# Unread products in eight forms on TensorE ahead of the recurrent layer

**Profile.** One profiled execution on the slowest core, in us unless ns is written; L12 is line 12 of the kernel. 1 busy time (PEld: TensorE's weight loads), 2 busy tenths in 40 slices (PEclk: granted clock), 3 DMA queues, 4 the chain that ended last, 5 costly groups with the idle time before them and its releaser, 6 DMA issues.

```text
span 1301.6 us, 25179 instructions
## 1 busy us (share of the span) xinstructions
PE 1294.9 (99%) x10754; PEld 762.7 (59%) x10754; DVE 644.9 (50%) x1457; ACT 285.9 (22%) x431; POOL 86.9 (7%) x115
## 2 busy tenths in 40 slices
PE   9999999999999999999999999999999999999998
PEld 5778888888997344444444444444444444444444
DVE  5988666666887344233433533423343353342435
ACT  4864344444693000010010010001001001000102
POOL 3301111111002110000000000000000000000100
PEclk9999999999999999999999999999999999999999
DMA  8735555556469999999999999999999999999992
GB/s 313 257 127 171 188 186 189 192 193 210 139 247 380 347 413 404 421 409 413 420 406 416 419 420 406 418 420 405 402 420 413 403 418 420 410 415 420 420 411 111
DMA packets 124823, 442.31 MB, mean 340 GB/s; under 512 B 7362, under 2 KB 18452, under 8 KB 110132
## 3 DMA queue, kind: packets, MB, share of 16 engines
q1 hardware_dynamic: 120096, 424.96, 82.8%
q0 software_dynamic: 4560, 15.85, 3.4%
q10 hardware_dynamic: 68, 0.02, 0.0%
HBM read 430.84 MB, written 9.57 MB: 338 GB/s over the span
## 4 chain that ended last, share of the span: by engine, by line
PE 98%; DMA 1%; ACT 0%; DVE 0%; SPq 0%; issue 0%
PE psum L1744 67%; PE psum L465 9%; PE psum L466 9%; PE psum L467 9%; PE psum L1249 1%; PE psum L1750 1%; DMA raw<-in_mla_w_in 1%; PE psum L1395 0%; PE psum L1404 0%; PE psum L1422 0%; PE psum L1696 0%; PE psum L1379 0%; PE psum L1509 0%; PE psum L1394 0%; ACT res L958 0%; PE psum L481 0%
## 5 line engine op out<-in xcount | busy, mean ns | idle before, releaser
L1744 PE MATMUL psum<-raw_more,hT 128*32 128x512 f32 x1656 | 535.7, 592 | 0.0
L1744 PE MATMUL psum<-raw,hT 128*32 128x512 f32 x1032 | 334.9, 592 | 0.0
L1744 PE MATMUL psum<-raw_more,xg_odd 128*32 128x512 f32 x1680 | 245.4, 592 | 0.0
L1744 PE MATMUL psum<-raw_more,xg 128*32 128x512 f32 x1704 | 241.8, 592 | 0.1
L1744 PEld LDWEIGHTS psum<-raw_more,hT 128*32 128x32 f32 x1656 | 146.9, 109 | 115.5 <-issue 114.5
L2556 DVE STREAM_TRANSPOSE hT<-hid 32x128 f32<-32x128 f32 x672 | 203.0, 302 | 10.3
L2546 DVE SCALAR_TENSOR_TENSOR hid<-hid,psum 96x512 f32<-96x512 f32 x55 | 37.5, 683 | 303.8 <-PE psum L1744 303.1
L1193 ACT ACTIVATE hid<-psum 96x1024 f32<-96x1024 f32 (+1 forms) x32 | 29.3, 915 | 663.7 <-PE psum L1744 475.3
L1744 PE MATMUL psum<-raw,xg_odd 128*32 128x512 f32 x1008 | 147.7, 592 | 0.0
L1744 PE MATMUL psum<-raw,xg 128*32 128x512 f32 x984 | 144.2, 592 | 0.0
L2533 DVE SCALAR_TENSOR_TENSOR hid<-hid,psum 96x1024 f32<-96x1024 f32 (+1 forms) x32 | 34.7, 1083 | 202.3 <-ACT hid L1193 202.3
(11 more groups left out here) (380 smaller groups left out, 1356.9 us busy)
## 6 DMA issues: line engine op xcount, KB each, us to landing
raw_more<-in_moe_w_gate SPq DMA_DIRECT2D x71, 1024.0 KB, 18.9
raw_more<-in_moe_w_up SPq DMA_DIRECT2D x70, 1024.0 KB, 18.8
raw_more<-in_moe_w_down SPq DMA_DIRECT2D x69, 1024.0 KB, 18.8
raw<-in_moe_w_down SPq DMA_DIRECT2D x43, 1024.0 KB, 18.8
raw<-in_moe_w_up SPq DMA_DIRECT2D x42, 1024.0 KB, 19.1
raw<-in_moe_w_gate SPq DMA_DIRECT2D x41, 1024.0 KB, 19.0
raw<-in_ffn_w_gate SPq DMA_DIRECT2D x14, 1024.0 KB, 5.1
raw<-in_ffn_w_up SPq DMA_DIRECT2D x14, 1024.0 KB, 5.1
```

The source lines that it names most:

```text
L1744: return pe.matmul(psum[rows_q, bank, cols], stationary, moving, start=start, stop=stop, tile_position=(0, rows_q.start), skip_group_check ...
```

**Old kernel.**

- median of 3 runs: 1303.78 us
- span of the profiled execution: 1301.6 us
- granted TensorE clock, mean: 1.000
- TensorE (PE) busy: 1294.9 us, 99%
- weight loads (PEld) busy: 762.7 us, 59%
- VectorE (DVE) busy: 644.9 us, 50%
- ScalarE (ACT) busy: 285.9 us, 22%
- DMA over the span: 340 GB/s

**Task.**

```python
h = h + swiglu(hn, ffn_w_gate[k], ffn_w_up[k], ffn_w_down[k])     # layer 0, width 3584
...
hn = rmsnorm(h, norm_mix[i])                                      # layer 1
gate_br, x_br = jnp.split(hn @ w_in, 2, axis=-1)
xc = causal_conv(x_br) + conv_b
r, i_g = sigmoid(xc @ w_a + b_a), sigmoid(xc @ w_x + b_x)          # by head
a = jnp.exp(-8 * r * softplus(-lam))
hs = associative_scan(combine, (a, sqrt(1 - a * a) * i_g * xc))
h = h + (hs * gelu(gate_br)) @ w_out
...
h = h + moe_swiglu(rmsnorm(h, norm_ffn[i]), ...)                   # 8 experts
```

**Patch.** Between the last feed-forward step and the first transposes of the recurrent layer TensorE gets 33 products that write PSUM banks 2 and 3 and that nothing reads. Their operands are the hidden activations of the last step, which are in SBUF already, and a tile of zeros. No semaphore is added, and no other engine's instructions change.

```diff
             ffn_step(STEPS - 1, last=True)
 
+            def trial_products():
+
+                still, moved = hTh_f[:, 1, 0], hTh_f[:, 0]
+                for n in range(4):
+                    pe.matmul(psum[:, 2], still, moved, start=n == 0, stop=n == 3)
+                for n in range(4):
+                    pe.matmul(psum[:, 2 + n % 2], still, moved, start=n < 2, stop=n >= 2, skip_group_check=True)
+                for n in range(3):
+                    pe.matmul(psum[:, 2], still, moved, start=True, stop=True)
+                for n in range(4):
+                    pe.matmul(psum[0:64, 2], still[:, 0:64], moved, start=n == 0, stop=n == 3)
+                for n in range(8):
+                    rows = slice(64 * (n % 2), 64 * (n % 2) + 64)
+                    pe.matmul(psum[:, 2 + n % 2], still[rows], moved[rows], start=n < 2,
+                              stop=n >= 6, tile_position=(rows.start, 0), skip_group_check=True)
+                for n in range(4):
+                    pe.matmul(psum[:, 2], zeros[:], zeros[:].unsqueeze(1).broadcast_to([P, 4, P]),
+                              start=n == 0, stop=n == 3)
+                for n in range(4):
+                    pe.matmul(psum[:, 2, 0:P], still, hTh_f[:, 0, 0], start=n == 0, stop=n == 3)
+                for n in range(2):
+                    pe.matmul(psum[:, 2], still.bitcast(F32), moved.bitcast(F32), start=n == 0, stop=n == 1)
+
+            trial_products()
             transpose_tokens(pe, 2, xn_lru, [0])
 
             keep_busy(6, X_TOK_BANK[0])
```

**After the run.** Run time went up by 0.61%.

The changed kernel took 1310.86 us (median of three, 1310.48 to 1313.21) against 1303.78 us: 7.08 us or 0.6% longer, ratio 1.0061 with a 95% interval of 1.0042 to 1.0081. The granted TensorE clock is 1.000 again.

What follows compares the result with a forecast made beforehand. TensorE was taken to bound the kernel, saturated where the products go: 4.3 + 1.3 + 0.5 + 1.7 = 7.8 us, less 0.4 us returned, 7.4 us on 1303.8 us. Forecast 1311.2 us, range 1309.8 to 1312.7.

Steps and rivals of the forecast that it cites:

- The path: Between feed-forward and recurrent layer: TensorE is saturated, so each new product ahead of the transposes moves all that follows.
- The strongest way to no slowdown: Expert layer: weight transfers starting independently of TensorE pace it and absorb the delay, 1303.8 us; chance within 0.2%: 0.03.
- The large term: New products on TensorE: 19 (eleven rounded, four with 64 stationary columns, four bfloat16) at 0.227 us, 4.3 us.
- The small terms: Remaining new products: row tiles 1.3 us, four rounded ones of 128 columns 0.5 us, two native ones 1.7 us.
- The eight row tiles: New products alternating between two array halves: 0.9 us overlapped in pairs, 1.8 us one by one; taken as 1.3 us.
- The four rounded products of 128 columns: Among the new products: near the 0.11 us of a transpose of that width, 0.5 us together.
- The two native ones: New native products of 512 columns: 0.86 us each, from a 256-column score product's 0.43 us; 1.7 us together.
- The return of 0.4 us: Recurrent layer's start: second token tile's normalization runs on during the products, TensorE waits less afterwards; some 0.4 us back.
- the forecast of 7.4 us: Whole kernel: added products sum to 7.8 us, less 0.4 us coming back; slower, chance 0.96.

**Why the prediction was right.**

**The cause.** The kernel is 7.08 us slower because TensorE executes in order, has no idle time where the products were put, and runs all 33 of them before it goes on. In the changed kernel's trace the transposes of the recurrent layer begin 7.68 us later against the last feed-forward product, all of it on the chain that ended last. The set put there twice made the kernel 15.03 us slower, the 19 plain products alone 4.33 us. That nothing reads the products saves nothing.

**The path: right.** The prediction took every new product to delay everything behind it. The expert layer began 7.10 us later and took 870.61 us in the profiled execution with and without the change. The strongest way to no slowdown that it named, weight transfers of the expert layer that pace it and absorb the delay, did not occur: a layer of unchanged length that begins 7.10 us later has absorbed nothing.

**The large term: right.** Nineteen products that pass 512 columns once were put at 0.227 us each, 4.3 us. In the kernel with these alone they took 4.30 us in the chain. The 64 columns and bfloat16 saved little or nothing: four products of 64 stationary columns took 0.92 us, four bfloat16 ones 0.88 us, four rounded ones over the whole array 0.91 us.

**The small terms: near, the row tiles by luck.** The eight row tiles were put at 1.3 us, midway between 0.9 us in full overlap and 1.8 us without any, and took 1.13 us. They overlapped in full: the two tiles of a pair begin within 0.01 us of each other, and the second and third pair cost 0.23 to 0.24 us each, as one product over the whole array does. What the prediction did not have is a price of going from one form to the other: the first and the last pair took 0.33 us each, 0.1 us more, and so did the product ahead of them, and the same in the other kernels that have the tiles. The number was near because this price stood in for the loss of overlap that had been assumed. The Trainium skill, page "TensorE: Matmul & The Clock Gate", section "Part 3: Packing small matmuls — row/col tiling", has tiles at different places of the array run concurrently, each further tile adding some 4 ns, with figures for tiles of 32 rows or columns. The trace agrees for these pairs of 64 rows, apart from the 0.1 us more at the first and at the last. The prediction had taken overlap of tiles from the expert layer, where a product is recorded with 592 ns and a group comes to 0.32 us each; that comparison does not show it, as recorded lengths overlap for whole-array products too (0.39 us recorded, 0.227 us apart). The chain shows it: 870.61 us for 8,095 records is 0.108 us each, about a quarter of the 0.44 us of a native record over the whole array (1.77 us for four).

The four rounded products of 128 columns, put at 0.5 us, took 0.40 us by the chain; at 0.10 us each they cost well above a quarter of a 512-column product. The two native ones, put at 1.7 us, took 1.77 us, 3.9 times a rounded product each.

**The return of 0.4 us: wrong.** The prediction had the second token tile's normalization run on during the products, so that TensorE would wait less afterwards. It did not run on. ScalarE has the copy of the first tile's transposes ahead of the second tile's last square, and waited 8.2 us for those transposes with the square behind that wait; from the transposes to the first three-term product it remained 8.48 us against 8.49 us before. The same page of the Trainium skill, in the section "Architectural detail: the array is 16× 32×32, not 1× 128×128", calls ScalarE's queue strictly first in, first out. This trace agrees: the square was issued only after the 8.2 us, though VectorE had finished its data at 337.38 us:

```profile
336.69 0.69 DVE L2291 TENSOR_TENSOR res<-res,psum 128x512 f32<-128x512 f32 x1 [0.90 <-PE psum L467]
...
345.23 0.62 ACT L1019 ACTIVATE xn_lru<-res 128x512 f32<-128x512 f32 x1
```

With the products moved behind the transposes ScalarE's wait was 0.5 us, and 0.37 us did come back in the trace. Only 0.19 us of that is the wait for the second tile; the other 0.18 us came back ahead of the layer's first product, where the program waits for ScalarE's copy of the first tile. So the term was also about twice what the wait that it names was worth.

**Where the 0.6 us between 7.68 and 7.1 went.** The timed runs cannot settle amounts of this size: the three of the changed kernel lie 2.7 us apart, and against the 1303.48 us that the kernel before took in eight further runs the difference is 7.38 us instead of 7.08. In the two profiled executions 0.24 us is a lead that the one of the changed kernel had before the products began. 0.35 us is a stop between the router's small products that is in the trace before the change and neither in the changed kernel's nor in those with the set twice, with the 19 plain products alone, or with the set behind the transposes. Its cause is open; from the begin of the recurrent layer's output product to the expert layer it is 32.2 us before the change and 31.9 us in the three kernels with products ahead of the transposes. So the forecast of 7.4 us came near in part by luck: 0.4 us that it subtracted did not come back, and in these executions 0.6 us that nobody foresaw stood in for it.

**What the runs do not settle.** With the products behind the transposes the time did not fall: 1310.98 us. The profiled execution, the slowest of the four, lost 0.76 us between the recurrent layer's output product and the expert layer, where TensorE waited for a parameter load that landed after 11.5 us instead of 10.0 us. If that holds for every execution was not tried. Nor was it tried what sets the 0.1 us more at a change between whole-array products and row tiles.

**What to carry to other kernels.**

On an engine that is busy without a gap, price added instructions by the distance between the starts of the nearest rows, not by their durations: a product recorded with 0.39 us cost 0.227 us. Before counting on other engines to run ahead during a delay, read their program order: work that stands behind a wait for the delayed engine waits with it. Price a change of form, too, and not only the products: here going into row tiles cost 0.2 us and leaving them 0.1 us. And a few tenths of a microsecond won early can be lost at a later place where several paths meet, as in one execution here at a load that was nearly late already.

**What the runs showed of the hardware.**

A bfloat16 product of 512 columns was hardly cheaper than a rounded float32 one, 0.22 against 0.227 us, and 64 stationary columns instead of 128 saved nothing (0.23 us). At 128 columns bfloat16 did save: the six products on zeros took 0.33 us, some 0.055 us each, where a rounded one took 0.10 us. Two row tiles of 64 rows cost what one whole-array product costs, 0.23 us a pair, with 0.1 us more for the product ahead of the tiles and for the first and the last pair. The gain's load of 512 KB, issued at the same place each time, took 10.0 to 11.5 us to land over the five profiled executions.
